# Routed experts of a MoE layer: gate and up weights requested apart from the down weights, first casts and the shared expert's wait moved

## The chip, the cores and the metric

The kernel runs on one core of a Trainium2 chip. Its time is the device time of one execution in microseconds. A core has TensorE (PE, matrix products and transposes), VectorE (DVE), ScalarE (ACT), GpSimd (POOL) and SyncE (SP), each with its own in-order instruction queue; they wait for one another by semaphores. Loads and stores are done by 16 DMA engines. In this kernel SyncE issues nearly all of them, and GpSimd the indirect ones (gather and scatter by a list of indices).

## What is computed

One layer of an encoder on x (512 tokens of 1024): token mixers with a residual, and then a mixture of experts. The change is in the second part, all in float32:

```python
h = rmsnorm(x, g_ffn) * (1.0 + sc2) + sh2
scores = sigmoid(h @ w_router)                 # 64 experts, 8 groups of 8
biased = scores + e_bias                       # best 4 groups, then best 8 experts
w = scores[chosen] / sum(scores[chosen]) * 2.5
y = swiglu(h, ws_gate, ws_up, ws_down)         # shared expert, width 256
for e in range(64):                            # the tokens that chose e
    y[tok] += w * swiglu(h[tok], we_gate[e], we_up[e], we_down[e])
x = x + gt2 * y
out = rmsnorm(x, g_final)
```

`swiglu(x, wg, wu, wd)` is `(silu(x @ wg) * (x @ wu)) @ wd`. Each expert has 1 MB (1024 x 256 float32) of gate, up and down weights each, and some 64 tokens.

## The kernel before

The first part (attention, gates, projections) is left alone by the change. Then come four stages.

**Output projection and norm.** For each of four token tiles TensorE makes the product with w_o (line 1886), VectorE adds the residual (lines 1311 and 1313, counted by `dve_u`), ScalarE sums the squares (line 781) and takes the root (line 898), VectorE applies norm and modulation (lines 1320 and 1322, `dve_h2r`). TensorE transposes the tile (line 1867), ScalarE and VectorE copy a half of it each (`h2_out`, lines 889 and 1298), and TensorE makes the router's product (line 1876). ScalarE's and VectorE's copies of the last tile come after everything of that tile.

**Routing and shared expert.** ScalarE makes the scores (line 902), VectorE selects experts and places (lines 1333 to 1388). Beside that TensorE makes the shared expert's gate and up products (`shared_products`, line 1897, into `bank` 3, 4, 0 and 1). Their activations are ScalarE's line 907 and VectorE's lines 1421 and 1423. The shared down products (line 1913) follow, among the first rows of the routed experts. The shared expert's three matrices come on one semaphore, `s_wsh`; gate and up into the third buffer of the experts' ring, down into the third down buffer, which is part of the region of w_o until that product is done.

**Routed experts.** One expert is one turn. float32 operands are split in two float32r parts. ScalarE casts the gate and up weights (`high_quarter`, line 925, four instructions to an expert, into one of two `gu_hi` buffers); the low part is weights minus cast, done in place over the weights: three quarters by VectorE (line 1474), the fourth by GpSimd (line 648). The token rows are gathered from DRAM, transposed, and split in the same way (line 918 on ScalarE, `rows_low`, line 1466, on VectorE). Then 24 products of three kinds (hi x hi, hi x lo, lo x hi) make gate and up. The tokens of an expert are found through a one-hot matrix (`one_hot`, line 1445 on VectorE, 512 elements to a partition) that TensorE multiplies with a table (`slots`, line 1963), from which VectorE takes the gather's indices (lines 1454 and 1461).

Each engine has its own written-out order for a turn e:

- TensorE: transposes of the activations of e-1 (line 1996), transposes of the rows of e+2 (`rows`, line 1974), down products of e-1 (`down`, line 2008), `slots` of e+4, gate and up products of e+1 (`gate_up`, line 1988, `pe_gu`).
- ScalarE: tanh of e (line 929), cast of the rows of e+2, two casts of the weights of e+2, half of the output of e-1 (line 937), two more casts.
- VectorE: copy of the transposed activations of e-1 (line 1486), activations of e (lines 1479 and 1482), `rows_low` of e+2, one-hot of e+4, two low quarters of e+2, the other half of the output of e-1 (lines 1493 and 1494), indices of e+4, the third low quarter. In the first four turns it then adds the shared expert's output (lines 1529 and 1530).
- GpSimd: gather of e+4 (line 711), scatter of e-1 (line 719), the fourth low quarter of e+2.

The weights stand in rings of three (`RING`): gate and up together, down apart. SyncE requests them by `w_expert`, lines 541 to 550: wait until the gate and up products of the buffer's last user are done, load gate and up (line 536), wait until its down products are done, load down (line 539). So in SyncE's queue the request for the next expert's gate and up weights stands behind the wait for the down products of the buffer whose gate and up products are a turn older. Turns 0 to 5 and 60 to 63 are written out, the others loop. Two blocks for experts with over 128 tokens (`OVF`) follow.

Of the kernel before, what the change touches and what calls it, by code (L numbers as in the profile page):

```python
# [22 lines left out]
P = 128  # L23
# [80 lines left out]
RING = 3  # L104
# [16 lines left out]
def build(nc, x, c, w_ada, b_ada, g_mix, w_in, b_gate, rpb, w_pa, w_pb, w_o, g_ffn, w_router, e_bias,  # L121
# [7 lines left out]
    with ExitStack() as ctx:  # L129
# [3 lines left out]
        def sem(name):  # L133
            return ctx.enter_context(nc.semaphore(name))
# [178 lines left out]
        s_gfin = sem("s_gfin")  # L313
        s_wgu = [sem(f"s_wgu_{i}") for i in range(4)]
        s_wd = [sem(f"s_wd_{i}") for i in range(4)]
        s_xn = [sem(f"s_xn_{i}") for i in range(2)]
        s_gather = [sem(f"s_gather_{i}") for i in range(4)]
        s_scatter = [sem(f"s_scatter_{i}") for i in range(4)]
        s_pair = [[sem(f"s_pair_{i}_{j}") for j in range(PBUF)] for i in range(3)]
# [67 lines left out]
        dve_zx = sem("dve_zx")  # L387
        s_md = sem("s_md")
        s_mrow = sem("s_mrow")
        dve_h2r = sem("dve_h2r")  # L390
# [64 lines left out]
        def _(sp):  # L455
# [115 lines left out]
            sp.wait_ge(dve_u, 4 * NT)  # L571
            sp.dma_start(wd[2], ws_down[0].rearrange("(k p) f -> p k f", p=P)).then_inc(s_wsh, 16)
            w_down(0, 0)
# [3 lines left out]
            sp.wait_ge(pe_sh, 4)  # L577
            w_gate_up(2, 2)
            sp.wait_ge(pe_sh, 4 + 2 * NT)
            w_down(2, 2)  # L580
            with sp.Fori(1, NE // RING) as i:
                for k in range(RING):
                    w_expert(RING * i + k, k, RING * i + k - 2)
            w_expert(NE - 1, 0, NE - 3)

            sp.wait_ge(dve_list, 1)
            for k in range(OVF):
                e = sp.value_load(ovlist[0:1, k:k + 1], min_val=0, max_val=NE - 1)
                w_expert(e, k + 1, NE - 2 + k)
            passes = sp.value_load(ovlist[0:1, 65:66], min_val=0, max_val=16)  # L590
# [176 lines left out]
        def _(act):  # L767
# [124 lines left out]
            for n in range(NT):  # L892
                if n:
                    h2_out(n - 1)
                act.wait_ge(dve_u, 4 * n + 4)
                sum_squares(x2[:, n, :], xs[:, n, :], n, act_ss)
                act.wait_ge(dve_var, 2 + n)
                act.activation(rt[:, n:n + 1], var[:, n:n + 1], ACT.Sqrt).then_inc(act_sd, 1)
            h2_out(NT - 1)

# [13 lines left out]
            def rows_high(n, b):  # L914

                act.wait_ge(pe_ht, n + 1)
                for h in range(2):
                    act.copy(rows_h[b][:, 4 * h:4 * h + 4, :],  # L918
                             bank[h][:, :].rearrange("p (k s) -> p k s", k=4)).then_inc(act_ht, 1)

            def high_quarter(n, s, b, q, loads):

                if q == 0:
                    act.wait_ge(s_wgu[s], 32 * loads)
                act.copy(quarters(gu_hi[b])[:, :, q], quarters(gu_full[s])[:, :, q]).then_inc(act_ehi, 1)  # L925

# [24 lines left out]

            for q in range(QUARTERS):
                high_quarter(0, 0, 0, q, 1)
            for q in range(QUARTERS):
                high_quarter(1, 1, 1, q, 1)
            for b in range(2):
# [42 lines left out]
        def _(dve):  # L999
# [502 lines left out]
            def period(i, k):  # L1502
# [5 lines left out]
                activations(e, k % 2)  # L1508
                rows_low(e + 2, k % 2)
                if isinstance(e, int) and NE - AHEAD <= e < NE + OVF - AHEAD:  # L1510
# [3 lines left out]
                elif ahead:  # L1514
                    one_hot(e + AHEAD, k, e + AHEAD, None)
                for q in range(QUARTERS - 2):
                    low_quarter(e + 2, (k + 2) % RING, k % 2, q)
# [105 lines left out]
        def _(pe):  # L1623
# [278 lines left out]

            pe.wait_ge(s_wsh, 48)
            shared_products(0, 0, 0, KD, 0, NT - 1)
# [131 lines left out]

            pe.wait_ge(dve_sh, 2)
            rows(0, 0, 16)
            slots(3, 3, 3)
# [77 lines left out]
```

## Time and profile before

| | |
|---|---|
| time, median of 3 runs | 1430.46 us (1428.02 to 1431.44) |
| the profiled execution | 1438.87 us |
| its span in the profile | 1437.1 us |
| TensorE, matrix products | busy 1280.5 us, 89% |
| TensorE, weight loads | 888.1 us, 62% |
| VectorE | 842.4 us, 59% |
| ScalarE | 551.5 us, 38% |
| GpSimd | 478.4 us, 33% |
| moved by DMA | 333.72 MB, 232 GB/s on average |

Times within the profile count from the start of the span. The profiled execution is a single one and stands 8.4 us over the median, so parts of its time are read from it, while the kernel's time is the median. An engine is busy while it runs an instruction that computes or moves data itself. Idle time of an engine matters only where another one that sets the end waits for it.

### The profile page before, as it was taken

The numbers are of one execution on the slowest core, as the hardware profiler recorded it, in microseconds if no ns is written. First come the engines' busy times: TensorE is split into PE (matmuls) and PEld (weight loads), VectorE is DVE, ScalarE is ACT, GpSimd is POOL, SyncE is SP. The second block draws the span as 40 slices with busy tenths as digits, with TensorE's granted clock in tenths as the row PEclk, the third lists the DMA queues.
The fourth block names the chain that finished last, engine by engine and source line by source line (L and its number), as shares of the span: only waits on it lengthen the run. The fifth ranks groups of instructions, "written<-read, shape, count | busy, mean of one in ns | idle before, by whom it ended". The sixth has DMA issues, their size and how long they took to land.

```text
span 1437.1 us, 16722 instructions
## 1 busy us (share of the span) xinstructions
PE 1280.5 (89%) x5462; PEld 888.1 (62%) x5463; DVE 842.4 (59%) x1503; ACT 551.5 (38%) x856; POOL 478.4 (33%) x326
## 2 busy tenths in 40 slices
PE   1999999999999978688999999999999999989756
PEld 1778787777764444366666666676666666666522
DVE  8446303433533335477777777777778777776327
ACT  3332223433310110334545555555555545544311
POOL 1334443235430000423433344344433343343200
PEclk8899999999999997899999999999999999999878
DMA  9767332122152412247888887888889889888368
GB/s 350 229 221 261 119 88 60 45 81 83 45 196 96 206 56 83 85 189 296 325 326 321 316 319 310 322 322 315 321 313 352 314 334 361 320 325 309 147 222 307
DMA packets 118096, 333.72 MB, mean 232 GB/s; under 512 B 18691, under 2 KB 67362, under 8 KB 89250
## 3 DMA queue, kind: packets, MB, share of 16 engines
q1 hardware_dynamic: 97936, 299.48, 55.7%
q0 software_dynamic: 19008, 33.60, 6.6%
q8 instruction: 27, 0.44, 0.1%
q10 hardware_dynamic: 1106, 0.05, 0.0%
q14 instruction: 19, 0.16, 0.0%
HBM read 328.82 MB, written 39.90 MB: 257 GB/s over the span
## 4 chain that ended last, share of the span: by engine, by line
PE 44%; DMA 12%; DVE 10%; issue 4%; ACT 4%; POOL 2%; SPq 1%; DVEq 0%; ACTq 0%; POOLq 0%
PE bank L1988 17%; DMA arena<-in_we_up 9%; PE bank L2008 8%; DVE arena L1445 4%; PE bank L1886 3%; PE bank L1974 3%; PE bank L1691 2%; PE bank L1849 2%; DMA arena<-pair_dram 2%; ACT gu_hi L925 2%; DVE gu_lo L1474 1%; PE bank L1897 1%; PE bank L1913 1%; PE bank L1963 1%; PE bank L1803 1%
## 5 line engine op out<-in xcount | busy, mean ns | idle before, releaser
L925 ACT CAST gu_hi<-arena 128x1024 fp32r<-128x1024 f32 x264 | 262.5, 1045 | 163.9 <-DMA arena<-in_we_up 163.7
L1474 DVE TENSOR_TENSOR gu_lo<-arena,gu_hi 128x1024 fp32r<-128x1024 f32 x195 | 235.0, 1233 | 91.4 <-ACT gu_hi L925 91.3
L2008 PE MATMUL bank<-arena 128*128 128x512 f32 x528 | 245.1, 608 | 20.7 <-DVE arena L1486 20.6
L711 POOL DMA_INDIRECT arena<-xn_dram,idx_t x66 | 83.9, 1271 | 425.8 <-DVE idx_t L1461 413.6
L648 POOL TENSOR_TENSOR gu_lo<-arena,gu_hi 128x1024 fp32r<-128x1024 f32 x69 | 164.3, 2383 | 167.8 <-ACT gu_hi L925 166.2
L1988 PE MATMUL bank<-gu_hi,rows_h 128*128 128x512 f32 x528 | 214.3, 406 | 6.6 <-POOL gu_lo L648 3.1
L1988 PE MATMUL bank<-gu_hi,rows_l 128*128 128x512 f32 x528 | 209.3, 396 | 0.0
L1988 PE MATMUL bank<-gu_lo,rows_h 128*128 128x512 f32 x528 | 208.6, 395 | 0.0
L648 POOL TENSOR_TENSOR w_lo<-arena,w_hi 128x1024 fp32r<-128x1024 f32 x46 | 119.9, 2608 | 223.4 <-ACT w_hi L795 223.4
L2008 PEld LDWEIGHTS bank<-arena 128*128 128x128 f32 x528 | 97.2, 194 | 122.6 <-issue 100.6
L1691 PE MATMUL bank<-h_hi,w_hi 128*128 128x512 f32 x368 | 149.3, 406 | 3.1 <-POOL w_lo L648 2.9
L1691 PE MATMUL bank<-h_hi,w_lo 128*128 128x512 f32 x368 | 146.3, 398 | 0.0
L1691 PE MATMUL bank<-h_lo,w_hi 128*128 128x512 f32 x368 | 146.2, 397 | 0.0
L1988 PEld LDWEIGHTS bank<-gu_hi,rows_h 128*128 128x128 f32 x528 | 100.6, 191 | 29.4 <-issue 7.0
L1988 PEld LDWEIGHTS bank<-gu_hi,rows_l 128*128 128x128 f32 x528 | 100.7, 191 | 21.7
L1988 PEld LDWEIGHTS bank<-gu_lo,rows_h 128*128 128x128 f32 x528 | 100.8, 191 | 19.4 <-issue 0.2
L1466 DVE TENSOR_TENSOR rows_l<-bank,rows_h 128x512 fp32r<-128x512 f32 x132 | 84.9, 685 | 25.8 <-ACT rows_h L918 25.6
L795 ACT CAST w_hi<-arena 128x1024 fp32r<-128x1024 f32 x46 | 48.0, 1044 | 135.1 <-DMA arena<-in_w_in 135.1
L1445 DVE TENSOR_TENSOR arena<-arena,posm 128x512 bf16<-128x512 f32 (+1 forms) x66 | 96.0, 1455 | 2.0 <-issue 2.0
L918 ACT CAST rows_h<-bank 128x512 fp32r<-128x512 f32 x132 | 70.9, 589 | 59.8 <-PE bank L1974 59.8
L719 POOL DMA_INDIRECT pair_dram<-arena,idx_r x66 | 67.2, 1018 | 57.1 <-DVE arena L1494 38.5
L1691 PEld LDWEIGHTS bank<-h_hi,w_hi 128*128 128x128 f32 x368 | 69.7, 189 | 22.7 <-POOL w_lo L648 5.3
(278 smaller groups left out, 1616.9 us busy)
## 6 DMA issues: line engine op xcount, KB each, us to landing
arena<-in_we_gate SPq DMA_DIRECT2D x66, 1024.0 KB, 7.2
arena<-in_we_up SPq DMA_DIRECT2D x66, 1024.0 KB, 10.0
arena<-in_we_down SPq DMA_DIRECT2D x66, 1024.0 KB, 5.4
arena<-in_w_ada SPq DMA_DIRECT2D x24, 1024.0 KB, 7.1
arena<-in_w_in SPq DMA_DIRECT2D x46, 512.0 KB, 4.2
arena<-pair_dram SPq DMA_DIRECT2D x4, 2048.0 KB, 17.1
arena<-pair_dram SPq DMA_DIRECT2D x8, 1024.0 KB, 15.3
arena<-in_w_o SPq DMA_DIRECT2D x1, 4096.0 KB, 15.8
```

The source lines that it names most:

```text
L648: pool.tensor_tensor(lo, full, hi.bitcast(F32), ALU.subtract).then_inc(done, 1)
L711: pool.indirect_dma_start(xg[k], None, xn_dram, bass.IndirectOffsetOnAxis(ap=idx_t[:, k, :], axis=0), bounds_check=last_token, oob_is_err= ...
L719: pool.indirect_dma_start(pair_dram, bass.IndirectOffsetOnAxis(ap=idx_r[:, k, :], axis=0), ysb[k], None, bounds_check=last_pair, oob_is_er ...
L795: act.copy(w_hi[u % WSLOTS], w_full[u % WSLOTS]).then_inc(act_whi, 1)
L918: act.copy(rows_h[b][:, 4 * h:4 * h + 4, :], bank[h][:, :].rearrange("p (k s) -> p k s", k=4)).then_inc(act_ht, 1)
L925: act.copy(quarters(gu_hi[b])[:, :, q], quarters(gu_full[s])[:, :, q]).then_inc(act_ehi, 1)
L1445: dve.tensor_tensor(onehot[k % 2], ids, place, ALU.is_equal).then_inc(dve_oh, 1)
L1466: ins = dve.tensor_tensor(rows_l[b][:, 4 * h:4 * h + 4, :], bank[h][:, :].rearrange("p (k s) -> p k s", k=4), rows_h[b][:, 4 * h:4 * h + 4 ...
L1474: return dve.tensor_tensor(quarters(gu_lo[s])[:, :, q], quarters(gu_full[s])[:, :, q], quarters(gu_hi[b])[:, :, q].bitcast(F32), ALU.subtract)
L1691: mm = pe.matmul(ps_proj[u % 2][:, :], w[u % WSLOTS][:, P * k:P * k + P], h[:, k, :], start=(i == 0), stop=(i == 3 * KD - 1))
L1988: mm = pe.matmul(bank[2 + b][:, :], h[b][:, j, :], w[:, :, j, :], start=(j == 0 and i == 0), stop=(j == KD - 1 and i == 2))
L2008: mm = pe.matmul(bank[4 + i][:, :], aT[b][:, j, :], wd[s][:, j, 512 * i:512 * i + 512], start=(j == 0), stop=(j == 1))
```

## The change

SyncE no longer takes an expert's three loads together. The gate and up weights of expert E are requested once gate_up(E-3) is done, and the down weights of E-1 after that, once down(E-4) is done. ScalarE's eight casts and with them GpSimd's low parts for experts 0 and 1 come ahead of ScalarE's copy of the last tile, where they came behind the shared expert's activations. The shared down weights get a semaphore of their own, awaited only where the shared down products begin. VectorE makes the one-hot ahead of `rows_low` in every turn. (The semaphore lists of four become lists of three, of which three were in use.)

```diff
@@ semaphores
+        s_wsd = sem("s_wsd")
@@ SyncE
             sp.wait_ge(pe_wo, 2 * NT)
             sp.wait_ge(dve_u, 4 * NT)
-            sp.dma_start(wd[2], ws_down[0].rearrange("(k p) f -> p k f", p=P)).then_inc(s_wsh, 16)
+            sp.dma_start(wd[2], ws_down[0].rearrange("(k p) f -> p k f", p=P)).then_inc(s_wsd, 16)
...
             sp.wait_ge(pe_sh, 4)
             w_gate_up(2, 2)
+
+            def w_gate_up_next(e, k):
+
+                sp.wait_ge(pe_gu, e - 2)
+                w_gate_up(e, k)
+
+            def w_down_next(e, k):
+
+                sp.wait_ge(pe_dn, e - 2)
+                w_down(e, k)
+
+            w_gate_up_next(3, 0)
             sp.wait_ge(pe_sh, 4 + 2 * NT)
             w_down(2, 2)
-            with sp.Fori(1, NE // RING) as i:
+            w_gate_up_next(4, 1)
+            w_down_next(3, 0)
+            w_gate_up_next(5, 2)
+            w_down_next(4, 1)
+            with sp.Fori(2, NE // RING) as i:
                 for k in range(RING):
-                    w_expert(RING * i + k, k, RING * i + k - 2)
-            w_expert(NE - 1, 0, NE - 3)
-
+                    w_gate_up_next(RING * i + k, k)
+                    w_down_next(RING * i + k - 1, (k - 1) % RING)
+            w_gate_up_next(NE - 1, 0)
+            w_down_next(NE - 2, 2)
             sp.wait_ge(dve_list, 1)
-            for k in range(OVF):
-                e = sp.value_load(ovlist[0:1, k:k + 1], min_val=0, max_val=NE - 1)
-                w_expert(e, k + 1, NE - 2 + k)
+            e0, e1 = [sp.value_load(ovlist[0:1, k:k + 1], min_val=0, max_val=NE - 1) for k in range(OVF)]
+            sp.wait_ge(pe_gu, NE - 2)
+            w_gate_up(e0, 1)
+            w_down_next(NE - 1, 0)
+            sp.wait_ge(pe_gu, NE - 1)
+            w_gate_up(e1, 2)
+            sp.wait_ge(pe_dn, NE - 2)
+            w_down(e0, 1)
+            sp.wait_ge(pe_dn, NE - 1)
+            w_down(e1, 2)
@@ ScalarE
                 act.activation(rt[:, n:n + 1], var[:, n:n + 1], ACT.Sqrt).then_inc(act_sd, 1)
+
+            def high_quarter(n, s, b, q, loads):
+
+                if q == 0:
+                    act.wait_ge(s_wgu[s], 32 * loads)
+                act.copy(quarters(gu_hi[b])[:, :, q], quarters(gu_full[s])[:, :, q]).then_inc(act_ehi, 1)
+
+            for n in range(2):
+                for q in range(QUARTERS):
+                    high_quarter(n, n, n, q, 1)
             h2_out(NT - 1)
...
-            for q in range(QUARTERS):
-                high_quarter(0, 0, 0, q, 1)
-            for q in range(QUARTERS):
-                high_quarter(1, 1, 1, q, 1)
             for b in range(2):
                 rows_high(b, b)
@@ VectorE
                 activations(e, k % 2)
-                rows_low(e + 2, k % 2)
...
                 elif ahead:
                     one_hot(e + AHEAD, k, e + AHEAD, None)
+                rows_low(e + 2, k % 2)
                 for q in range(QUARTERS - 2):
@@ TensorE
-            pe.wait_ge(s_wsh, 48)
+            pe.wait_ge(s_wsh, 32)
             shared_products(0, 0, 0, KD, 0, NT - 1)
...
             pe.wait_ge(dve_sh, 2)
+            pe.wait_ge(s_wsd, 16)
             rows(0, 0, 16)
```

## Rows read from the trace of the kernel before

**Rows 1.** Windows by stage: stretch, length, busy us (x instructions) by engine, TensorE's clock, DMA share, GB/s.
```profile
core 0: us, PE busy (x) PEld busy (x) DVE busy (x) ACT busy (x) POOL busy (x), PEclk, DMA share, GB/s
527.60:614.90 87.30, 58.89 (x221) 31.91 (x219) 43.85 (x131) 16.89 (x24) 16.73 (x9) 0.80 0.22 84
...
631.30:1333.50 702.20, 663.45 (x2849) 462.09 (x2848) 518.88 (x810) 367.05 (x496) 284.86 (x183) 0.99 0.83 320
```
**Rows 2.** Timeline of TensorE: the first instructions of five turns (start us, us).
```profile
631.28 0.39 PE L1996 MATMUL bank<-ident,arena 128*128 128x128 f32 x2
...
815.44 0.39 PE L1996 MATMUL bank<-ident,arena 128*128 128x128 f32 x2
...
825.64 0.39 PE L1996 MATMUL bank<-ident,arena 128*128 128x128 f32 x2
...
838.09 0.39 PE L1996 MATMUL bank<-ident,arena 128*128 128x128 f32 x2
...
1333.52 0.39 PE L1996 MATMUL bank<-ident,arena 128*128 128x128 f32 x2
```
**Rows 3.** Waits in the loop, 631.3 to 1333.5: total us, times, longest.
```profile
ACT gu_hi L925 <- DMA arena<-in_we_up: 158.5, 58, 4.9
...
PE bank L1963 <- DVE arena L1445: 22.8, 24, 1.2
```
**Rows 4.** Timeline of two turns, engine by engine (idle before and its releaser in brackets).
```profile
820.19 0.33 SPq L539 DMA_DIRECT2D arena<-in_we_down  x1
...
825.19 0.15 DVE L1461 TENSOR_SCALAR idx_t<-info 128x1 uint32 x1
...
832.11 2.00 ACT L925 CAST gu_hi<-arena 128x1024 fp32r<-128x1024 f32 x2 [4.08 <-DMA arena<-in_we_up]
...
828.78 2.35 POOL L648 TENSOR_TENSOR gu_lo<-arena,gu_hi 128x1024 fp32r<-128x1024 f32 x1
...
818.58 0.68 DVE L1445 TENSOR_TENSOR arena<-arena,posm 128x512 bf16<-128x512 f32 x1
...
828.78 2.90 DVE L1445 TENSOR_TENSOR arena<-arena,posm 128x512 bf16<-128x512 f32 x1
...
831.92 0.55 PE L1963 MATMUL bank<-shared,arena 128*128 x4 [1.04 <-DVE arena L1445]
```
**Rows 5.** DMA issues in the loop (median us to landing) and a full stretch of the windows.
```profile
arena<-in_we_up SPq DMA_DIRECT2D x62, 1024.0 KB, 10.0
arena<-xn_dram,idx_t POOLq DMA_INDIRECT x61, 6.8
...
1003.00:1005.00 2.00, 2.00 (x15) 1.80 (x14) 0.53 (x2) 0.38 (x1) 1.69 (x2) 1.00 1.02 430
```
**Rows 6.** Timeline between the output projection and the first rows.
```profile
530.46 0.20 ACT L898 ACTIVATE rt<-var 128x1 f32<-128x1 f32 x1 [0.22 <-DVE var L1057]
...
540.32 8.48 PE L1897 MATMUL bank<-arena 128*128 128x384 f32 x16 [10.98 <-DMA arena<-in_ws_down]
...
549.72 0.58 ACT L889 COPY arena<-bank 128x512 f32<-128x512 f32 x1 [19.06 <-PE bank L1867]
...
575.29 7.66 ACT L925 CAST gu_hi<-arena 128x1024 fp32r<-128x1024 f32 x8
...
576.41 12.50 POOL L648 TENSOR_TENSOR gu_lo<-arena,gu_hi 128x1024 fp32r<-128x1024 f32 x5 [166.21 <-ACT gu_hi L925]
...
583.12 0.69 DVE L1423 TENSOR_TENSOR arena<-arena,bank 128x512 f32<-128x512 f32 x1
...
593.78 1.95 PE L1974 MATMUL bank<-ident,arena 128*128 128x128 f32 x8 [11.70 <-DMA arena<-xn_dram,idx_t]
```
**Rows 7.** Timeline of turn 0 and of the last turn; line 1530 (ns min/median/max).
```profile
624.03 0.26 PE L1963 MATMUL bank<-shared,arena 128*128 128x9 bf16 x4 [2.60 <-DVE arena L1445]
...
1346.86 3.78 PE L2008 MATMUL bank<-arena 128*128 128x512 f32 x4 [7.97 <-DVE arena L1486]
...
L1530 DVE TENSOR_TENSOR arena<-arena x4: 1276/1297/3306, 628.8 to 667.8; 128x1024 f32<-128x1024 f32 x4
```

More of the change, by code:

```diff
@@ L313, in build @@
         s_gfin = sem("s_gfin")
-        s_wgu = [sem(f"s_wgu_{i}") for i in range(4)]
-        s_wd = [sem(f"s_wd_{i}") for i in range(4)]
+        s_wgu = [sem(f"s_wgu_{i}") for i in range(RING)]
+        s_wd = [sem(f"s_wd_{i}") for i in range(RING)]
         s_xn = [sem(f"s_xn_{i}") for i in range(2)]
-        s_gather = [sem(f"s_gather_{i}") for i in range(4)]
-        s_scatter = [sem(f"s_scatter_{i}") for i in range(4)]
+        s_gather = [sem(f"s_gather_{i}") for i in range(RING)]
+        s_scatter = [sem(f"s_scatter_{i}") for i in range(RING)]
         s_pair = [[sem(f"s_pair_{i}_{j}") for j in range(PBUF)] for i in range(3)]
@@ L919, in rows_high @@
                              bank[h][:, :].rearrange("p (k s) -> p k s", k=4)).then_inc(act_ht, 1)
[L921 to L925, printed above, removed]
             def tanh(n, b):
```

## The prediction

> **What bounds the kernel now.** I read the windows by stage first [rows 1]. The loop over the experts holds 702 of the 1437 us, TensorE is busy in 94% of it at a granted clock of 0.99, and no other engine comes near that. Ahead of it stands a stretch of 87 us with TensorE busy in only two thirds, at a clock of 0.80. So the loop is bound by TensorE, the stretch ahead of it by chains.
>
> How good the loop is says TensorE's own rhythm [rows 2]: each expert's turn opens with two transposes of line 1996. The turn from 815.44 to 825.64 us took 10.20 us, the next one 12.45. 10.20 is the shortest there is. From 631.28 to 1333.52 us there are 62 turns, 11.33 us on average, 1.13 more than the shortest, 70 us in all.
>
> Where they go, the waits say [rows 3]: TensorE waits 22.8 us, 24 times, for the one-hot of VectorE, and ScalarE 158.5 us, 58 times, for the up weights. The timeline of one long turn ties the two together [rows 4]. The loads of expert e+3's down weights and of e+4's gate and up weights are issued at one point, when `down` is done (820.19, 4.75 us into the turn). The casts of the next turn begin only when they have landed, at 832.11, 6.5 us into it, where ScalarE had been idle for 4.08 us. VectorE's and GpSimd's low parts hang on the casts, so the indices of the gather come late (825.19 of the turn before), and GpSimd, which has gather, scatter and low part in one queue, starts its low part 3.6 us after the indices, at 828.78. At that moment the one-hot starts too, and takes 2.90 us instead of the 0.68 of the turn before. TensorE begins its slot products at 831.92, 1.04 us late, and after that pause its four small products take 0.55 us until the next ones start, where without a pause they are hidden in the stream. That isn't in the waits, which is why they explain less than 70 us.
>
> **The loads moved (SyncE).** The gate and up weights of expert e+4 are now issued when gate_up(e+1) is done, at the start of a turn, the down weights where they were. The request comes 4.7 us earlier, and nothing of the down weights (1 MB of 3) stands ahead of it. From issue to landing the up weights take 10.0 us now, the median, behind the down and gate weights [rows 5]. Two of the three MB alone I estimate at 10.0 less the 2.4 us that 1.05 MB take at the 430 GB/s of a full stretch [rows 5], 7.6 us. They land 7.6 us into a turn of 10.2, for casts that begin 2.3 us into the next one: 5 us to spare. The down weights land some 12 us after the turn began, and are read two turns later. So the casts never wait, and ScalarE's turn ends at 7.5 us (two casts, the eviction at 4.7, two casts).
>
> Can the queues deliver it? In the loop packets hold the 16 engines for 83% of the time, at 320 GB/s [rows 1]: 9.4 us of each 11.33, under 10.2. It fits, at 92%. But the pauses between go, so lateness can add up if the slowest of the 16 engines needs more than 10.2: this is a rival.
>
> **The one-hot ahead of `rows_low` (VectorE).** It starts at 1.6 us of the turn instead of 3.1. The low part of GpSimd starts 3.6 us after the indices. With the one-hot free, VectorE's order gives indices at 6.8 and GpSimd's low part 0.1 to 2.5 us into the next turn; the one-hot is held to 3.1; then indices 7.6, low part 1.0 to 3.3, one-hot 3.9; then 8.4 and 1.8 to 4.2, when the one-hot is through first. In each case it is done by 4.6, when TensorE asks for it. `rows_low` (1.3 us) is up to 2.2 us later, and is needed a turn later: hidden; were it not, 1.3 us a turn. GpSimd's low part ends by 4.8, and gate_up starts at 4.7: the narrowest place of all.
>
> So the turns come to 10.2, and I put 10.3, since turns with a punctual one-hot took 10.20 to 10.45. 62 x 10.3 = 638.6. Turns 1 to 3 also carry the two shared-expert operations on VectorE (1.2 and 1.3 us, up to 3.31 when held [rows 7]), on top of 8.4 us a turn (518.88 over 62 [rows 1]): 10.9, more if held, so some 4 us together (0 to 8). 702.2 - 642.6 = **59.6 us**; bounds 69.8 (all turns 10.20) and 37 (10.6, and 8).
>
> **The shared expert and the casts moved ahead.** TensorE now waits 10.98 us, to 540.32, for the shared down weights, which its first product doesn't read [rows 6]. Without that it starts at 529.3, and even at the 8.48 us of the present row it is done at 537.8, the transposes at 538.9 or before. But the eight casts of experts 0 and 1 now stand ahead of ScalarE's copy `h2_out` of the last tile: from 530.7, 7.66 us, to 538.3. So ScalarE, not TensorE, releases the router: the copy goes from 549.72 to 538.4, 11.4 us earlier. Were the casts not there, it would be 3 us more. The chain from there (scores, selection, positions) is the same work.
>
> GpSimd's five low parts move from 576.41 (12.5 us) to 531.8, until 544. Behind 541 they meet VectorE's selection, before that the last tile's modulation, which the casts hide. I take 1.2 us: half of one low part (12.5/5), bounds 0 and 2.5. The long one-hot of [rows 4] is the nearest row. The Trainium skill's SBUF page (SBUF — State Buffer, Who interferes with whom) says that a VectorE instruction with two SBUF inputs is held for the whole of a GpSimd instruction that reads SBUF; by that rule the loss would lie at the upper bound of 2.5, and the total at 1344. No row of this trace shows the two side by side in this stage.
>
> Then the gather. Now GpSimd finishes the low parts first, the gather starts at 589 and TensorE's first rows wait 11.70 us, to 593.78. With GpSimd free, gather 0 starts behind its indices (575.2 now) and lands 4.7 us later, and TensorE waits only for the second shared activation, over at 583.81 now. Less 11.4 and plus 1.2 that is 573.6: **20.2 us** (bounds 18.9 and 21.4). From there to gate_up(0), 21.1 us, nothing changes. The down weights of expert 2 will be requested behind the wait for gate_up(0), at no cost: they are read three turns on.
>
> In turn 0 TensorE waits 2.60 us for the one-hot [rows 7]; ahead of the two instructions of `rows_low` and the wait for their cast it is done 1.4 us earlier, at 622.6: **1.4 us** (0 to 2.6).
>
> **The end of the loop.** The last overflow block's weights land late, and down(63) waits 7.97 us [rows 7]. The casts come on time, but VectorE's order holds the copy of turn 63 behind the low parts: it ends about 8.2 us into the turn of 1333.52, not 13.3. That is 5.0 us, and up to 7.6 with the slow products (the 8 took 6.26 us to 1353.12) at the usual 3.7: **6.5 us**.
>
> **The sum.** 59.6 + 20.2 + 1.4 + 6.5 = 87.7 us. The profiled execution took 1438.87 us (span 1437.1), 8.4 more than the median of the three runs: it would come to 1351.2, the median to 1430.46 - 87.7 = 1342.8, so **1343 us**.
>
> **Rivals.** *The DMA engines bound the loop.* For it: 92% needed on average, and every load waits for the slowest of 16. Against: at the 430 GB/s of a full stretch the 3.63 MB of an expert (320 GB/s for 11.33 us [rows 1]) take 8.4 us. If the slowest engine needs 11.0 us for each expert, the loop takes 682 us, gains 20, and the time is 1430.5 - 48 = 1382.
> The skill's DMA page (DMA: Bandwidth & Descriptors, Where 436 GB/s comes from) puts a core's HBM side at about 358 GB/s; at 3.63 MB that would be an estimated 10.1 us for each expert, and the forecast would stay; full stretches of [rows 5] are above it.
> *GpSimd and VectorE drive each other.* One-hot held by the low part 0.6, then `rows_low`, two low parts, `y_out`, indices 4.9, then 5.9 to the end of GpSimd's low part: 11.4 us, if the one-hot is caught by every low part. Then the loop gains nothing and the time is 1402. Against it: as counted above, a late low part starts behind the one-hot, which breaks the circle.
> *Only the waits shown come back*, 38 us of the loop's instead of 60: 1430.5 - 66 = 1364. For it: waits are what the view shows; against: the slow starts belong to them.
> *Slower.* The gathers go through the same engines and take 6.8 us from issue [rows 5]. A gather is issued 8.8 us into a turn and its rows are transposed at the start of the second next. In a full queue a landing of L gives a turn of (8.6 + L)/2. The kernel gets slower only if the turn exceeds 11.33 + 28/62 = 11.8 us, so L above 15 us; at L = 16 the turn is 12.3, and the time 1430.5 - 28 + 60 = 1462.
>
> **How the numbers follow.** Forecast 0.72; DMA bound 0.11; circle 0.06; only the waits 0.05; slower 0.03; the rest, gains that cancel, 0.03. The forecast's own bounds: 69.8 + 21.4 + 2.6 + 7.6 = 101, so 1329; and 37 + 18.9 + 0 + 5 = 61, so 1370. The range goes from 1328 to 1378, which takes in the third rival and part of the first. Faster by over 0.3% (about what a measurement tells from none) 0.94, same 0.02, slower 0.04.
>
> **What would show it.** Right: turns near 10.2 us; no wait of ScalarE for the up weights; the one-hot waits of TensorE gone though one-hots of up to 2.9 us remain; no wait at the first shared product; rows(0) near 574, gate_up(0) near 595. Wrong: turns of 11 us with ScalarE waiting for DMA (first rival), or with TensorE waiting for GpSimd's low part or the one-hot (second), or for a gather.

## The result, and the profile after

The changed kernel takes **1377.51 us** (median of 4 runs, 1376.06 to 1381.01); the kernel before took 1430.95 us on the same chip (median of 4, 1428.02 to 1434.21). The ratio is 0.963, with a 95% interval of 0.960 to 0.966: 53.4 us less, where 87.7 were forecast. The time lies 34.5 us above the forecast of 1343 and only just under the upper end of the range.

Line numbers have moved: the one-hot is now line 1470 (1445 before), VectorE's low part 1499 (1474), GpSimd's 673 (648), the indices 1486 (1461), ScalarE's casts 929 (925), the transposes that open a turn 2021 (1996), the slot products 1988 (1963), `gate_up` 2013 (1988), `down` 2033 (2008), the transposes of the rows 1999 (1974).

The windows of the changed kernel, cut at the same events as [rows 1] (stretch, length, busy us by engine, clock, DMA share, GB/s): the stretch ahead of the first `gate_up`, which took 87.3 us and takes 66.4, and the 62 turns of the loop.

```profile
core 0: us, PE busy (x) PEld busy (x) DVE busy (x) ACT busy (x) POOL busy (x), PEclk, DMA share, GB/s
523.00:589.40 66.40, 55.62 (x220) 31.15 (x219) 44.58 (x131) 16.90 (x24) 17.82 (x9) 0.92 0.30 109
...
602.80:1277.20 674.40, 665.84 (x2849) 462.24 (x2848) 595.68 (x811) 367.31 (x496) 289.72 (x186) 1.00 0.89 336
```

The loop took 702.2 us and takes 674.4. TensorE counts as busy in 98.7% of it, and yet a turn takes 10.88 us on average, not 10.20. VectorE is where something grew: 518.9 us before, 595.7 now, for the same instructions (810 and 811 in the records). Two lines of the page, the first for ScalarE's casts, the second for the one-hot (count | busy us, mean ns of one | idle before):

```profile
L929 ACT CAST gu_hi<-arena 128x1024 fp32r<-128x1024 f32 x264 | 263.1, 1051 | 0.0
L1470 DVE TENSOR_TENSOR arena<-arena,posm 128x512 bf16<-128x512 f32 (+1 forms) x66 | 171.0, 2592 | 2.4 <-issue 2.3
```

The casts no longer wait for any load; in the loop before they waited 158.5 us [rows 3]. And the one-hot, an instruction of 0.68 us when nothing disturbs it, takes 2.59 us on average; the rows of its line give a median of 2.92:

```profile
L1470 DVE TENSOR_TENSOR arena<-arena,posm x66: 682/2923/3074, 559.2 to 1259.0; 128x512 bf16<-128x512 f32 x64, 128x512 bf16 x2
```

TensorE's waits between 570 and 1300 us (total us, times, longest) hardly mention it. The longest sum and that for the one-hot, which was 22.8 us in [rows 3]:

```profile
PE bank L2033 <- DVE arena L1511: 6.0, 3, 3.1
...
PE bank L1988 <- DVE arena L1470: 1.1, 1, 1.1
```

The timeline of one turn, which opens at 908.53, and of the first part of the next (start us, us; idle before in brackets) shows where it happens:

```profile
908.53 0.39 PE L2021 MATMUL bank<-ident,arena 128*128 128x128 f32 x2
...
910.07 2.38 POOL L673 TENSOR_TENSOR gu_lo<-arena,gu_hi 128x1024 fp32r<-128x1024 f32 x1
...
910.08 2.92 DVE L1470 TENSOR_TENSOR arena<-arena,posm 128x512 bf16<-128x512 f32 x1
...
913.14 0.47 PEld L1988 LDWEIGHTS bank<-shared,arena 128*128 128x128 bf16 x4 [0.72 <-issue]
...
913.15 0.55 PE L1988 MATMUL bank<-shared,arena 128*128 x4
...
917.41 0.15 DVE L1486 TENSOR_SCALAR idx_t<-info 128x1 uint32 x1
...
918.36 1.29 POOL L736 DMA_INDIRECT arena<-xn_dram,idx_t  x1 [5.91 <-DVE idx_t L1486]
...
919.37 0.39 PE L2021 MATMUL bank<-ident,arena 128*128 128x128 f32 x2
...
919.95 1.01 POOL L744 DMA_INDIRECT pair_dram<-arena,idx_r  x1 [0.30 <-issue]
...
920.92 2.98 DVE L1470 TENSOR_TENSOR arena<-arena,posm 128x512 bf16<-128x512 f32 x1
...
920.99 2.36 POOL L673 TENSOR_TENSOR gu_lo<-arena,gu_hi 128x1024 fp32r<-128x1024 f32 x1
```

Follow it as a circle. GpSimd's low part runs from 910.07 to 912.45. The one-hot comes up at the same moment and ends at 913.00, 0.55 us behind the low part: it did its own work only afterwards. Behind it stand `rows_low`, two low parts, the output, the indices (917.41, 4.41 us after the one-hot's end). The indices release the gather, behind which GpSimd's queue has scatter and low part: 920.99 to 923.35, 5.94 us after the indices. That is where the next one-hot stands, and it ends at 923.90. Around the circle it is 0.55 + 4.41 + 5.94 = 10.90 us, and that is the turn: TensorE's turns open at 908.53, 919.37 and 930.33 (10.84 and 10.96). Of the turns between 659 and 1201 us nearly all take 10.7 to 11.0.

The loop ran into this by itself, and back into it. In turns 2 to 6 the one-hot ends 2.7, 3.3, 3.9, 4.0 and 4.5 us into the turn, and near 4.5 it stays. In the turn of 1201.62 a gather that starts late puts the low part behind the one-hot, which is free (0.73 us); that turn takes 12.10 us, the next one 10.21, and from the one after that the low part starts 1.5 us into the turn again and the turns take 10.8.

Where TensorE spends the extra 0.6 us is shown by the chain that ended last (start us, us, what); behind these three links come transposes and `down`, 4.57 us in both kernels that are compared in experiment 1:

```profile
891.55 0.55 PE bank L1988 x4
892.10 0.09 issue
892.19 5.72 PE bank L2013 x24
```

### The profile page after: what moved, and what is told of

The parts are those of the page before. It is cut to its first block, busy times and chain, and to the rows that moved or that the text cites. A ratio compares the mean times of both kernels' runs of the same rounds, so it can differ in the third digit from the quotient of the medians.

```text
span 1374.3 us, 16725 instructions
## 1 busy us (share of the span) xinstructions
PE 1274.3 (93%) x5462; PEld 884.0 (64%) x5463; DVE 916.7 (67%) x1503; ACT 551.6 (40%) x856; POOL 478.8 (35%) x326
## 4 chain that ended last, share of the span: by engine, by line
PE 63%; DVE 7%; DMA 2%; POOL 2%; issue 2%; ACT 1%; SPq 0%; DVEq 0%; POOLq 0%; ACTq 0%
PE bank L2013 26%; PE bank L2033 16%; PE bank L1999 4%; PE bank L1911 4%; PE bank L1716 2%; PE bank L1874 2%; PE bank L1988 2%; DMA arena<-pair_dram 2%; PE bank L1922 1%; PE bank L1938 1%; DVE gu_lo L1499 1%; PE bank L2021 1%; PE bank L1828 1%; PE bank L1877 1%; POOL w_lo L673 1%
## 5 line engine op out<-in xcount | busy, mean ns | idle before, releaser
L2033 PE MATMUL bank<-arena 128*128 128x512 f32 x528 | 242.0, 602 | 7.8 <-DVE arena L1511 7.8
L2013 PE MATMUL bank<-gu_lo,rows_h 128*128 128x512 f32 x528 | 205.7, 390 | 0.0
L1470 DVE TENSOR_TENSOR arena<-arena,posm 128x512 bf16<-128x512 f32 (+1 forms) x66 | 171.0, 2592 | 2.4 <-issue 2.3
L958 ACT ACTIVATE arena<-bank 128x256 f32<-128x256 f32 x66 | 25.4, 385 | 237.0 <-PE bank L2013 237.0
L2013 PEld LDWEIGHTS bank<-gu_lo,rows_h 128*128 128x128 f32 x528 | 99.2, 188 | 19.3 <-issue 0.5
L1162 DVE COPY arena<-bank 128x512 f32<-128x512 f32 x15 | 12.8, 852 | 116.9 <-PE bank L1716 116.9
```

Of the source, the lines that this page charges most:

```text
L1470: dve.tensor_tensor(onehot[k % 2], ids, place, ALU.is_equal).then_inc(dve_oh, 1)
L2013: mm = pe.matmul(bank[2 + b][:, :], h[b][:, j, :], w[:, :, j, :], start=(j == 0 and i == 0), stop=(j == KD - 1 and i == 2))
L2033: mm = pe.matmul(bank[4 + i][:, :], aT[b][:, j, :], wd[s][:, j, 512 * i:512 * i + 512], start=(j == 0), stop=(j == 1))
```

## The experiments

Each was timed against the kernel before; in the batches that took 1432.6 (the first four), 1432.3 (the next three) and 1431.5 us (the last).

**1. The one-hot back behind `rows_low`.** Everything else of the change stays.

```diff
+                rows_low(e + 2, k % 2)
                 (one_hot of e + AHEAD)
-                rows_low(e + 2, k % 2)
```

> The changed kernel with one thing back as it was: VectorE makes rows_low ahead of the one-hot. In the changed kernel every turn takes 10.8 us and every one-hot is held by GpSimd's low part (2.9 us). Theory 1 (circle): one-hot, rows_low, two low parts, output, indices, gather, scatter, GpSimd's low part and the held one-hot again make 10.8 us and set the turn. With rows_low (1.3 us) ahead of the one-hot it is outside the circle, which then takes 9.5 us; GpSimd's low part is over when the one-hot starts at 3.1 us; turns of 10.2 to 10.3, 1340 to 1348 us. Theory 2 (the slowest of the 16 DMA engines needs 10.8 us for an expert): turns stay at 10.8 us, 1374 to 1380 us. Theory 3 (products, 99% busy, are the pace): also 1374 to 1380.

Measured: 1346.29 us (1344.09 to 1348.42), ratio 0.939 (0.934 to 0.945): 31.2 us faster than the changed kernel, 86.3 faster than the kernel before. The window of its 62 turns, 638.65 us or 10.30 a turn, with TensorE busy in 99.7% of it and DMA at 0.93:

```profile
606.50:1245.15 638.65, 636.68 (x2850) 451.08 (x2849) 471.18 (x810) 367.25 (x496) 287.42 (x185) 1.00 0.93 354
```

A turn on its timeline, and the same links of its chain:

```profile
811.52 0.39 PE L2021 MATMUL bank<-ident,arena 128*128 128x128 f32 x2
...
811.93 2.37 POOL L673 TENSOR_TENSOR gu_lo<-arena,gu_hi 128x1024 fp32r<-128x1024 f32 x1
...
813.46 1.29 DVE L1491 TENSOR_TENSOR rows_l<-bank,rows_h 128x512 fp32r<-128x512 f32 x2 [0.31 <-ACT rows_h L953]
814.67 0.68 DVE L1470 TENSOR_TENSOR arena<-arena,posm 128x512 bf16<-128x512 f32 x1
...
815.65 0.10 PEld L1988 LDWEIGHTS bank<-shared,arena 128*128 128x128 bf16 x1 [0.24 <-issue]
...
816.08 0.25 PE L1988 MATMUL bank<-shared,arena 128*128 x4
...
818.45 0.15 DVE L1486 TENSOR_SCALAR idx_t<-info 128x1 uint32 x1
```

```profile
816.24 0.08 PE bank L1988 x4
816.32 5.57 PE bank L2013 x24
```

Here `rows_low` (813.46) occupies VectorE while GpSimd's low part runs; it reads one of its two operands from PSUM, and its two instructions keep their 1.29 us. The one-hot comes up at 814.67, 0.37 us after the low part has ended, and takes 0.68; the median over the kernel is 682 ns. It ends at 815.35, and TensorE takes the first of it as weights at 815.65, while the last `down` product still runs. The two chains give the price of the late one-hot term by term: slot products 0.41 to 0.55 us instead of 0.08, a pause of up to 0.10, and `gate_up` 5.72 instead of 5.57. With the 4.57 us of the other links the turn shown comes to 10.93 against 10.22; over the kernel the median turn is 10.82 against 10.22, 0.6 us more. The indices come 6.93 us into the turn, not 8.9. So the swap, the one-hot ahead of `rows_low`, costs 35.8 us in the loop (674.46 against 638.65, each from turn 1 to turn 63); 3.1 of it comes back in turn 0 (13.4 against 16.5 us), where the one-hot in front does come sooner. The theory that the DMA engines bound the turn at 10.8 falls: in this kernel they deliver one expert in 10.2.

**2. GpSimd's low part ahead of its scatter.** VectorE's order stays as changed.

```diff
                     gather(e + AHEAD, (k + AHEAD) % RING)
+                low_quarter(e + 2, (k + 2) % RING, k % 2, QUARTERS - 1)
                 if not isinstance(e, int) or e:
                     scatter(e - 1, (k - 1) % RING)
-                low_quarter(e + 2, (k + 2) % RING, k % 2, QUARTERS - 1)
```

> The changed kernel, but GpSimd does its low part ahead of the scatter in every turn (gather, low part, scatter). The one-hot stays ahead of rows_low. Theory 1 (circle): the scatter's 1.3 us leave the circle of 10.8 us, which is then 9.5; the low part starts 1.3 us earlier against the one-hot and is over or nearly over when it starts; turns of 10.2 to 10.4, 1340 to 1355 us. Theories 2 (DMA engines) and 3 (products): turns of 10.8 us, 1374 to 1380.

Measured: 1349.66 us (1345.42 to 1350.76), ratio 0.940 (0.935 to 0.946). The circle can be cut on the other engine as well:

```profile
810.39 2.39 POOL L673 TENSOR_TENSOR gu_lo<-arena,gu_hi 128x1024 fp32r<-128x1024 f32 x1
...
811.83 0.39 PE L2021 MATMUL bank<-ident,arena 128*128 128x128 f32 x2
...
813.38 0.68 DVE L1470 TENSOR_TENSOR arena<-arena,posm 128x512 bf16<-128x512 f32 x1
```

The low part starts 1.4 us ahead of the turn and is over when the one-hot comes up. The one-hot itself and its place are those of the changed kernel; only what it meets is gone, and 62 turns take 643.9 us instead of 674.5. Turns 2 to 4 take 11.6 to 11.8 us; experiment 7 shows why.

**3. The loads as before.** SyncE requests the three matrices of an expert at one point again; the rest stays changed.

```diff
...
-                    w_gate_up_next(RING * i + k, k)
-                    w_down_next(RING * i + k - 1, (k - 1) % RING)
+                    w_expert(RING * i + k, k, RING * i + k - 2)
...
```

> The changed kernel with SyncE's old order of the loads (all three of an expert's loads behind the down products); the moved casts, the shared expert's wait and the one-hot ahead of rows_low stay. All theories: casts wait for the up weights again and turns go back to 11.0 to 11.5 us; 1385 to 1412 us. If the loads in the new order were what now holds the turn (theory 2), the turn would not get longer than 10.9: 1374 to 1382.

Measured: 1405.45 us (1396.83 to 1412.79), ratio 0.978 (0.972 to 0.985): 27.9 us slower than the changed kernel. Turns 1 to 63 take 700.9 us, as before the change, and the casts' wait is back (ScalarE's casts are line 906 in this kernel):

```profile
ACT gu_hi L906 <- DMA arena<-in_we_up: 175.5, 62, 5.3
```

The earlier request is what takes the casts' wait away, and nothing else in the change does.

**4. The casts back to where they were.**

```diff
-            for n in range(2):
-                for q in range(QUARTERS):
-                    high_quarter(n, n, n, q, 1)
             h2_out(NT - 1)
 ...
+            for n in range(2):
+                for q in range(QUARTERS):
+                    high_quarter(n, n, n, q, 1)
             for b in range(2):
```

> The changed kernel with the eight casts of experts 0 and 1 back behind the shared expert's activations; everything else of the change stays. Between the output projection and the first expert: VectorE's two modulation instructions (3.40 and 3.26 us in the changed kernel) are back at 1.28 and 1.22, the last tile's copy comes some 4 us earlier than in the changed kernel, and the gather behind GpSimd's five low parts some 9 us later. Net 5 us slower than the changed kernel: 1380 to 1385 us. Rival: the modulation held by GpSimd cost more than the earlier gathers brought: 1370 to 1376.

Measured: 1384.76 us (1382.15 to 1387.79), ratio 0.966 (0.960 to 0.972). The medians lie 7.3 us apart, the ratios 4.4 us, and the intervals of the ratios overlap. Its loop takes 674.5 us like that of the changed kernel. Turn 1 opens at 610.3 instead of 602.8, but 2.9 of these 7.5 us lie ahead of the edit: the last residual addition starts at 526.66 here and at 523.76 there. From that addition to gate_up(0) it is 70.3 us against 65.6, and these 4.6 us are what the casts' place is worth in these two executions. The casts start at 556.36, the low parts and so the first gather come late, and TensorE waits 10.7 us for it:

```profile
556.36 7.66 ACT L929 CAST gu_hi<-arena 128x1024 fp32r<-128x1024 f32 x8
```

```profile
PE bank L1999 <- DMA arena<-xn_dram,idx_t: 10.7, 1, 10.7
```

**5. The swap alone, in the kernel before.**

```diff
-                rows_low(e + 2, k % 2)
                 (one_hot of e + AHEAD)
+                rows_low(e + 2, k % 2)
```

> The kernel before with one part of the change alone: VectorE makes the one-hot ahead of rows_low. Theory 1 (circle): with the late up weights the casts still set the turn; the one-hot is held in some turns but is asked for later, so the old loss at the one-hot goes and a new one at the casts stays; 1420 to 1436 us, no clear difference from the kernel before, as the run with the old load order (1405 us) less the 24 us of the earlier start suggests. Rival: held one-hots alone were the loss of the kernel before, and the earlier place cures it: 1385 to 1400.

Measured: 1425.01 us (10 runs, 1415.21 to 1428.38) against 1432.3, ratio 0.9937 (0.9911 to 0.9964). The same edit that costs 31.2 us beside the earlier loads brings some 7 without them, though here too the one-hot is held more than in the kernel before (median 2.18 us, before 0.91):

```profile
L1445 DVE TENSOR_TENSOR arena<-arena,posm x66: 681/2176/3626, 569.1 to 1303.0; 128x512 bf16<-128x512 f32 x64, 128x512 bf16 x2
...
ACT gu_hi L925 <- DMA arena<-in_we_up: 160.6, 61, 5.1
```

The turn is set by the loads there (ScalarE waits 160.6 us for them), and an order on VectorE can move little.

**6. Casts behind the last tile's copy**, in the kernel of experiment 1.

```diff
+            h2_out(NT - 1)
             for n in range(2):
                 for q in range(QUARTERS):
                     high_quarter(n, n, n, q, 1)
-            h2_out(NT - 1)
```

> The version with rows_low ahead of the one-hot again (1346 us), and ScalarE's eight casts of experts 0 and 1 behind its copy of the last tile (still ahead of the scores). Theory: the copy no longer waits for the casts, and VectorE's modulation is no longer held by GpSimd's low parts, so the router starts 4 us earlier; but then the five low parts lie beside VectorE's selection, and the scores wait for the casts (7.7 us), which eats the gain: 1342 to 1352 us. Rival: the low parts hold each two-input instruction of the selection once: 5 to 10 us slower, 1352 to 1357.

Measured: 1347.63 us (1346.85 to 1348.95), ratio 0.942 (0.939 to 0.945): no gain against experiment 1. The timeline says why:

```profile
530.60 0.59 ACT L914 COPY arena<-bank 128x512 f32<-128x512 f32 x1 [4.87 <-PE bank L1892]
...
531.08 7.67 ACT L929 CAST gu_hi<-arena 128x1024 fp32r<-128x1024 f32 x8
...
540.07 0.38 ACT L937 ACTIVATE arena<-bank 128x256 f32<-128x256 f32 x1
```

Counted from the last residual addition (523.44 here, 523.76 in the changed kernel), the copy is 4.2 us earlier, but the scores are ScalarE's too and wait until the casts are done: 540.07, in the changed kernel 539.59. From that addition to turn 1 it is 83.1 us here and 81.4 in experiment 1.

**7. Both orders that cut the circle** (edits of 1 and 2 together).

```diff
+                rows_low(e + 2, k % 2)
                 (one_hot of e + AHEAD)
-                rows_low(e + 2, k % 2)
 ...
+            low_quarter(e + 2, (k + 2) % RING, k % 2, QUARTERS - 1)
             scatter(e - 1, (k - 1) % RING)
-            low_quarter(e + 2, (k + 2) % RING, k % 2, QUARTERS - 1)
```

> Both ways out of the circle at once: rows_low ahead of the one-hot, and GpSimd's low part ahead of the scatter. If each alone already leaves TensorE's products as the pace (10.2 us a turn), both together give nothing more: 1342 to 1350 us. If something of the circle was left in either, it gets 5 us or more faster: under 1340.

Measured: 1351.08 us (1349.31 to 1352.31), ratio 0.945 (0.941 to 0.948), one-hot median 681 ns, 643.3 us for the 62 turns. One cut is enough; the second brings nothing, and the time lies 1 us above the range expected. The intervals of the two ratios overlap, but the traces show where the loop is 4.7 us longer than in experiment 1: turns 1 to 4 take 12.0, 11.75, 11.77 and 11.76 us against 10.20 to 10.36, and all but a few of the others are alike. With the low part ahead of the scatter, it meets the shared expert's addition (line 1555) four times, which then takes 3.29 us (in experiment 1 once 3.30, then 1.27 to 1.30), and the one-hot ends over 5 us into the turn.

**8. The circle made longer.** In the kernel of experiment 1 VectorE's third low part goes ahead of output and indices. No instruction is added, and the one-hot keeps its good place.

```diff
+                low_quarter(e + 2, (k + 2) % RING, k % 2, QUARTERS - 2).then_inc(dve_elo, 1)
                 (y_out)
                 (indices)
-                low_quarter(e + 2, (k + 2) % RING, k % 2, QUARTERS - 2).then_inc(dve_elo, 1)
```

> The fast version (rows_low ahead of the one-hot, 1346 us, turns of 10.2 us), but VectorE makes its third low quarter (1.22 us) ahead of the output and the indices in every turn. VectorE's work stays the same, but the quarter now lies between the one-hot and GpSimd's low part. Theory 1 (circle): from 9.5 us the circle gets to 10.8 us, GpSimd's low part starts 1.3 us later in the turn (at 1.6), meets the one-hot at 3.1 and holds it; turns of 10.7 to 11.2 us, 1372 to 1400 us. Rival (only the place of the one-hot in the turn mattered, not the length of the way round): turns stay at 10.2 to 10.3, 1342 to 1350 us.

Measured: 1373.43 us (1371.57 to 1374.47), ratio 0.959 (0.957 to 0.960): 27 us slower than experiment 1, with the same work. Its 62 turns take 664.9 us and alternate, mostly between 10.4 and 11.0:

```profile
897.40 0.39 PE L2021 MATMUL bank<-ident,arena 128*128 128x128 f32 x2
...
898.60 2.37 POOL L673 TENSOR_TENSOR gu_lo<-arena,gu_hi 128x1024 fp32r<-128x1024 f32 x1
...
900.54 0.99 DVE L1470 TENSOR_TENSOR arena<-arena,posm 128x512 bf16<-128x512 f32 x1
...
906.06 0.15 DVE L1486 TENSOR_SCALAR idx_t<-info 128x1 uint32 x1
...
907.84 0.39 PE L2021 MATMUL bank<-ident,arena 128*128 128x128 f32 x2
...
909.37 2.37 POOL L673 TENSOR_TENSOR gu_lo<-arena,gu_hi 128x1024 fp32r<-128x1024 f32 x1
...
910.98 1.32 DVE L1470 TENSOR_TENSOR arena<-arena,posm 128x512 bf16<-128x512 f32 x1
...
912.45 0.55 PE L1988 MATMUL bank<-shared,arena 128*128 x4
```

With the indices 8.66 us into the turn instead of 6.93, GpSimd's low part starts 1.2 to 1.5 us into the next and its tail catches the one-hot even in its later place: 0.99 and 1.32 us instead of 0.68, and the slow slot products of 0.55 us are back. The circle, taken from the end of one low part to the end of the next, is 0.56 + 4.53 + 5.68 = 10.77 us, and the 62 turns take 10.72 on average. So the moment of the indices is what counts, through GpSimd's queue, and not the one-hot's place as such.

## Why the prediction missed

**The loads moved, and whether the queues deliver: right, one size off.** The casts' wait is gone, undoing the edit brings it back (175.5 us, experiment 3), and the engines carry a turn of 10.2 (experiment 1). The landing of the up weights was estimated at 7.6 us; it stayed at 10.0 in the changed kernel (9.2 in experiment 1). The 5 us to spare covered that. The first rival, a turn of 11 us set by the DMA engines, was put at 1382, near the time that came out, and is wrong all the same: its sign would have been ScalarE waiting for loads.

**The one-hot ahead of `rows_low`: this step failed.** The prediction counted three turns (held to 3.1, held to 3.9, then free) and concluded "In each case it is done by 4.6, when TensorE asks for it". The first two came as counted (3.3 and 3.9 us in turns 3 and 4), the free one did not. Three things in the step are wrong.

First, a one-hot isn't through because it began first. In the third turn counted, it runs from 1.6 to 2.3 and the low part starts at 1.8, in the midst of it. The trace before had no such case: its held one-hots began with the low part, at most 0.02 us ahead, or behind it. Experiment 5 has them:

```profile
865.97 3.63 DVE L1445 TENSOR_TENSOR arena<-arena,posm 128x512 bf16<-128x512 f32 x1
...
866.69 2.35 POOL L648 TENSOR_TENSOR gu_lo<-arena,gu_hi 128x1024 fp32r<-128x1024 f32 x1
```

The one-hot began 0.72 us ahead and still ends 0.56 us behind the low part; at 821.77, 0.76 us ahead, it takes 0.69. So the third one-hot too would have been held, by an estimate from these figures to 1.8 + 2.4 + 0.5 = 4.7 us. In the changed kernel it happens in turn 6: the low part starts 0.03 us after the one-hot, which is held to 4.5.

Second, TensorE asks earlier. The slot products start behind the last `down` product, 4.6 us into the turn, but their weights, the one-hot, are taken from 4.1 us on (815.65 in experiment 1), while that product runs: there the one-hot is over 3.8 us into the turn and the products cost 0.08 us on the chain; in the changed kernel it is over at 4.5, all four loads of weights start behind it (913.14), and the products cost 0.55.

Third, the circle does not break. The late low part was to find the one-hot already through, "which breaks the circle". But a late one-hot lengthens the turn, and everything that hangs on TensorE's turn, the one-hot's next start among it, comes later by as much. The turn settles at the length of the circle, where each low part meets each one-hot: 62 turns of 10.88 instead of 10.30. The rival that described this was priced at 0.6 + 4.9 + 5.9 = 11.4 us a turn and given 6%. Measured, the three parts are 0.55, 4.41 and 5.94: the middle one was 0.5 too long, and that made the circle look as if it would take the whole gain. Experiments 1, 2 and 8 cut or lengthen it at three places, and the time follows each.

The hold itself was no surprise: the one-hot of 2.90 us stands in [rows 4], and here each of a like length ends 0.55 us after GpSimd's instruction. The Trainium skill's SBUF page (SBUF — State Buffer, Who interferes with whom) describes it as an exclusive lock on a shared pair of ports. The trace agrees with the length of the hold, 910.07 + 2.38 against an end at 913.00; that a one-hot which began first is held too, the lines above show.

**The loop's sum.** 59.6 us were forecast, 27.8 came (702.2 to 674.4). This is the mis-sized term, by 31.8 us; the three others together brought 30.4 instead of 28.1. The 642.6 us forecast for the loop with the swap are near what it takes without it, 638.65. The bound of 37 us (turns of 10.6 and 8 us beside) was too near as well, since the only source of slow turns that it allowed for was an occasional hold.

**The stretch ahead: right in size, partly for another reason.** The last residual addition of VectorE, in front of everything that the change touches, starts 4.6 us earlier in this execution (523.76, before 528.37); that is not the change's. Less this, gate_up(0) comes 20.9 us earlier (589.38, before 614.86), where 20.2 were forecast. So near a hit is partly luck, as costs and gains that the prediction left out nearly cancel. The parts:

```profile
525.97 7.66 ACT L929 CAST gu_hi<-arena 128x1024 fp32r<-128x1024 f32 x8
...
527.13 3.40 DVE L1345 SCALAR_TENSOR_TENSOR arena<-arena,rs 128x1024 f32<-128x1024 f32 x1
...
535.07 0.59 ACT L914 COPY arena<-bank 128x512 f32<-128x512 f32 x1 [1.45 <-PE bank L1892]
...
570.04 1.16 PE L1999 MATMUL bank<-ident,arena 128*128 128x128 f32 x8 [1.78 <-DVE arena L1448]
```

Not ScalarE's casts hold the copy of the last tile, which end at 533.63, but VectorE's modulation: it is held by GpSimd's low parts (3.40 us, and 3.26 for line 1347 behind it; 1.29 and 1.23 in experiment 4, where they don't meet), 4.1 us, of which 1.45 show as ScalarE's wait. The contention was put at 1.2 us (bounds 0 and 2.5) and behind 541, with the part ahead of it hidden by the casts. The router's products took 3.65 us instead of 1.97: TensorE had stood idle for 3.93 us, waiting for the modulation, and its granted clock was 0.50 (1.2 GHz) from 535.9 to 539.5 us, where the same products before ran at 1.00 (2.4 GHz). The prediction had neither. It also left out two gains: one-hots that GpSimd's low parts drew out here before (2.80 us at 576.52, 2.59 at 579.51) take 0.68, and from rows(0) to gate_up(0), where "nothing changes", it is 19.3 us instead of 21.1. With all this rows(0) is at 574.65 on the clock of the trace before, forecast 573.6. Of the gain, the casts' new place is worth 4.6 us by itself (experiment 4). Behind the copy they would be no better (experiment 6): ScalarE has to do them somewhere ahead of the gather, and the scores wait behind them then. The prediction's 3 us more "were the casts not there" are thus not to be had by moving them behind the copy.

**Turn 0: 3.0 us instead of 1.4** (16.4 to 13.4). TensorE's wait for the one-hot fell from 2.60 [rows 7] to 1.11 us, as forecast, and `gate_up` behind it then ran quicker: its granted clock was 1.00 from 597.3 to 602.7 us, and 0.76 behind the longer wait, before (624.2 to 631.2) as in experiment 1 (599.3 to 606.5), where single products show 0.63 us instead of 0.39. The forecast had the wait and not the clock. But turn 1 took 14.85 us: GpSimd's low part meets the shared expert's addition (line 1555), which takes 3.26 us, and `down` waits for the copy queued behind it:

```profile
603.08 3.26 DVE L1555 TENSOR_TENSOR arena<-arena 128x1024 f32<-128x1024 f32 x1
...
606.73 5.38 PE L2033 MATMUL bank<-arena 128*128 128x512 f32 x8 [2.68 <-DVE arena L1511]
```

**The end of the loop: right,** 6.5 us forecast, 6.5 measured (103.6 to 97.1 from the last turn to the end). The wait of down(63) is 3.08 us, before 7.97 [rows 7], 4.9 less where 5.0 were forecast; its products took 5.40 us instead of 6.26, not the usual 3.7, and the rest lies elsewhere.

**The sum.** Between the two profiled executions 62.8 us lie: 4.6 ahead of the change, 20.9, 3.0, 27.8 and 6.5. Less the 4.6 that is 58.2, and the medians differ by 53.4. The profiled execution of before was 7.9 us above the median of 1430.95, that of the changed kernel 1.4 below its own. Of these 9.4 us, 4.6 lie ahead of the change; which stage held the other 5 isn't known.

## What to carry to other kernels

Don't take an engine's order as free because the wait that it feeds looks covered. Ask when the consumer first touches the operand; an operand that TensorE loads as weights is taken while the product before still runs. If GpSimd and VectorE both read SBUF on a path that closes on itself, add up the path around. Here its length lay between the turn hoped for and the turn of before, and the turn took that length, with almost no wait to show for it. A view of the waits that is nearly empty, beside a median duration that has tripled (0.91 to 2.92 us), was the sign. Where two edits act on one rhythm, time each with and without the other: here the swap alone brought 7 us, and beside the earlier loads it cost 31. And when two kernels are compared by stages, count from the last event that the edit can't have moved: 2.9 to 4.6 us lay ahead of it here.

## What the runs showed of the hardware

- A VectorE instruction with two SBUF operands that meets a GpSimd instruction on SBUF is drawn out beyond that one's end: one-hot 0.68 us free, up to 3.07 in the changed kernel, ending 0.55 to 0.57 behind GpSimd's; modulation 1.29 and 3.40; shared addition 1.28 [rows 7] and 3.26. It is held also when it began first, by up to 0.72 us (3.63 us in experiment 5), and not at 0.76. With one operand in PSUM (`rows_low`) two instructions kept their 1.29 us beside GpSimd's low part (experiment 1).
- A one-hot ready 4.5 instead of 3.8 us into the turn costs TensorE nothing in the waits but 0.6 us on the chain: 0.3 to 0.5 in four small products, up to 0.1 in the pause, 0.15 in the `gate_up` behind them.
- One core sustained 354 GB/s over 639 us, with the DMA share at 0.93 (experiment 1), while the up weights landed 9.2 us after their request, sooner than the 10.0 at 320 GB/s before. The Trainium skill (DMA: Bandwidth & Descriptors, Where 436 GB/s comes from) puts the HBM side of a core at about 358 GB/s; the mean of 354 is close under it, but the 2 us at 430 GB/s in [rows 5] are above it, so that it shows here as no ceiling of a short stretch.
